# Short products of 32 weight columns in the dense stream, in place of three pairs of idle transposes

**Profiler page.** One profiled execution on the slowest core, in us unless ns is written; L12 is line 12 of the kernel. 1 busy time (PEld: TensorE's weight loads), 2 busy tenths in 40 slices (PEclk: granted clock), 3 DMA queues, 4 the chain that ended last, 5 costly groups with the idle time before them and its releaser, 6 DMA issues.

```text
span 975.0 us, 20507 instructions
## 1 busy us (share of the span) xinstructions
PE 965.2 (99%) x8299; PEld 949.9 (97%) x8299; DVE 686.2 (70%) x1060; ACT 535.6 (55%) x775; POOL 122.3 (13%) x81
## 2 busy tenths in 40 slices
PE   7999999999999999999999999999999999999998
PEld 7999999999999999999999999989999999999998
DVE  4767667477879968777676646596587588888752
ACT  6544454346558955455544555487565665455531
POOL 0111110000035000012111103300001022222100
PEclk9999999999999999999999999999999999999999
DMA  7766575555554545576655764344335354665762
GB/s 245 241 193 206 172 251 168 187 174 175 171 177 131 172 131 173 174 242 190 203 185 181 235 199 147 125 145 131 114 119 176 113 173 149 200 209 175 245 205 69
DMA packets 169085, 172.35 MB, mean 177 GB/s; under 512 B 5684, under 2 KB 166974, under 8 KB 168894
## 3 DMA queue, kind: packets, MB, share of 16 engines
q1 hardware_dynamic: 169006, 171.45, 55.3%
q10 hardware_dynamic: 16, 0.00, 0.0%
HBM read 170.39 MB, written 1.06 MB: 176 GB/s over the span
## 4 chain that ended last, share of the span: by engine, by line
PE 96%; DVE 2%; DMA 1%; ACT 0%; SPq 0%; issue 0%; DVEq 0%
PE acc L733 86%; PE part L779 1%; PE acc L779 1%; PE part L819 1%; DMA xraw<-in_x 1%; PE part L843 1%; DVE wl L473 1%; PE part L1127 1%; PE part L829 1%; PE part L1148 1%; DVE al L1923 0%; PE part L1327 0%; PE part L863 0%; PE part L1117 0%; PE part L1308 0%; PE part L942 0%
## 5 line engine op out<-in xcount | busy, mean ns | idle before, releaser
L454 ACT ACTIVATE wh<-raw 128x1024 fp32r<-128x1024 f32 (+2 forms) x292 | 317.4, 1112 | 272.9 <-PE acc L733 118.7
L473 DVE TENSOR_TENSOR wl<-raw,wh 128x1024 fp32r<-128x1024 f32 (+3 forms) x294 | 391.9, 1373 | 52.6 <-ACT wh L454 51.3
L733 PE MATMUL acc<-ah,wh 128*128 128x256 f32 x1520 | 424.8, 280 | 0.7 <-DVE al L1923 0.3
L733 PE MATMUL acc<-ah,wl 128*128 128x256 f32 x1520 | 420.7, 277 | 0.0
L733 PE MATMUL acc<-al,wh 128*128 128x256 f32 x1520 | 420.7, 277 | 0.0
L733 PEld LDWEIGHTS acc<-ah,wh 128*128 128x128 f32 x1520 | 285.2, 188 | 4.6 <-issue 3.4
L733 PEld LDWEIGHTS acc<-ah,wl 128*128 128x128 f32 x1520 | 285.4, 188 | 0.0
L733 PEld LDWEIGHTS acc<-al,wh 128*128 128x128 f32 x1520 | 285.2, 188 | 0.1
L2779 POOL TENSOR_TENSOR sil<-sil,rstd 128x512 f32<-128x512 f32 x33 | 61.5, 1865 | 307.4 <-ACT sil L1445 215.3
L733 PE MATMUL acc<-hh,wh 128*128 128x256 f32 x352 | 98.0, 278 | 0.0
L733 PE MATMUL acc<-hh,wl 128*128 128x256 f32 x352 | 97.8, 278 | 0.0
(11 more groups left out here) (443 smaller groups left out, 1527.2 us busy)
## 6 DMA issues: line engine op xcount, KB each, us to landing
raw<-in_ffn_w_up SPq DMA_DIRECT2D x33, 1024.0 KB, 5.3
raw<-in_ffn_w_down SPq DMA_DIRECT2D x24, 1408.0 KB, 6.4
raw<-in_w_in SPq DMA_DIRECT2D x33, 1024.0 KB, 5.3
raw<-in_ffn_w_gate SPq DMA_DIRECT2D x32, 1024.0 KB, 5.3
raw<-in_w_out SPq DMA_DIRECT2D x8, 1024.0 KB, 5.2
raw<-in_w_proj_attn SPq DMA_DIRECT2D x4, 1024.0 KB, 5.2
raw<-in_w_proj_mlstm SPq DMA_DIRECT2D x4, 1024.0 KB, 5.2
raw<-in_xa_w_kv SPq DMA_DIRECT2D x4, 1024.0 KB, 5.2
```

Of the source, the lines that this page charges most:

```text
L454: nc.scalar.activation(wh[:, slot, a * nw:b * nw], raw[:, slot, a * nw:b * nw], ACT.Copy).then_inc(S("w_hi"), 1)
L473: nc.vector.tensor_tensor(wl[:, slot, a * nw:b * nw], raw[:, slot, a * nw:b * nw], f(wh[:, slot, a * nw:b * nw]), SUB).then_inc(S("w_lo"), 1)
L733: ins = mm(dst, a, b, start=st and q == 0, stop=en_ and q == 2, skip_group_check=True)
```

**Old kernel.**

- median of 3 runs: 981.33 us (976.51, 981.33, 981.72)
- the profiled execution: 976.72 us, its span 975.0 us
- TensorE matmul busy: 965.2 us, 99%, 8299 instructions
- weight loads busy: 949.9 us, 97%
- VectorE, ScalarE, GpSimd busy: 70%, 55%, 13%
- chain that ended last: TensorE 96%, of it line 733 86%
- DMA: 172.35 MB, mean 177 GB/s

**Reference program.**

```python
def first_block(x, ...):
    h = rms_norm(x, ffn1_norm[l])
    x = x + FFN_RESIDUAL_WEIGHT * swiglu(h, ffn1_w_gate[l], ffn1_w_up[l], ffn1_w_down[l])
    h = rms_norm(x, mix_norm[l])
    z = h @ w_in[l] + b_in[l]
    ...
    x = x + merged @ w_out[l]          # window attention and mLSTM, gated
    h = rms_norm(x, ffn2_norm[l])
    x = x + FFN_RESIDUAL_WEIGHT * swiglu(h, ffn2_w_gate[l], ffn2_w_up[l], ffn2_w_down[l])
    return rms_norm(x, final_norm)

def second_block(x, mem, ...):
    proj = rms_norm_2(h, norm_mix[l]) @ w_in[l]
    ...                                 # gated linear attention and latent attention
    h = h + jnp.concatenate([o_gla, o_mla], axis=-1) @ w_out[l]
    ...                                 # cross attention on mem
    h = h + xo.reshape(b, s, XA_HEADS * XA_HEAD_DIM) @ xa_w_o[l]
    ...
    h = h + (jax.nn.silu(g_conv) * (fn @ ffn_w_up[l])) @ ffn_w_down[l]
    return h
```

**Change tried.** A parameter `narrow=(k, bank)` of `product` issues one product of the first 32 weight columns of block k with the 256 moving columns of the high part, ahead of that block's own products, into a bank that is not read before it is next written. It is used in the first written-out pass of each up projection, at two places of the down projections, and at four places of the mixers' dense layers. The three pairs of transposes are removed, and all three up projections now have two slabs written out ahead of a loop that starts at 2.

```diff
-            def two_transposes(bank):
-
-                if bank is Q[4]:
-                    pe.wait_ge(*signal("g1_ok", 1))
-                nc.tensor.transpose(bank[:, 0:124], ident[0:124, :], ident[0:124, 0:124])
-                nc.tensor.transpose(bank[:, P:P + 120], ident[0:120, :], ident[0:120, 0:120])
-
...
             def product(s, i, nk, n, xh, xl, k0=0, first=True, last=True, tokens=False,
-                        before=None, width=P, part=None, used=(1, 1), nw=256, c0=0):
+                        before=None, width=P, part=None, used=(1, 1), nw=256, c0=0, narrow=None):
...
                         if before is not None:
                             before(k)
+                        if narrow is not None and narrow[0] == k:
+                            mm(narrow[1][0:32, 0:T], wh[:, slot, k * nw + c0:k * nw + c0 + 32], xh[:, k0 + k, :],
+                               start=True, stop=True, skip_group_check=True)
...
-                    product(s + 1, 0, 8, n + 1, xh, xl, before=lambda k: (k == 4 and norm_spread(st), k == 6 and two_transposes(Q[4])))
+                    product(s + 1, 0, 8, n + 1, xh, xl, before=lambda k: k == 4 and norm_spread(st))
...
-                    product(s + k, 0, 8, n + k, xh, xl, before=normed_input(st) if k == 0 else
-                            (lambda j: j == 2 and two_transposes(Q[5])) if (name, k) == ("pm", 1) else None)
+                    product(s + k, 0, 8, n + k, xh, xl, before=normed_input(st) if k == 0 else None,
+                            narrow=(3, Q[5]) if (name, k) == ("pm", 0) else None)
...
-                first = 2 if st == "n8" else 1
-                for r in range(2 * first - 2):
+                for r in range(2):
                     pe.wait_ge(free_sem(n + r), (n + r - 2) // 2 + 2)
-                    product(s + r, 1, 8, n + r, ah, al, before=(lambda k: k == 2 and two_transposes(Q[5])) if r else None)
-                with pe.Fori(first, FP) as i:
+                    product(s + r, 1, 8, n + r, ah, al, narrow=(2, Q[5 if st == "n8" else 4]) if r == 0 else None)
+                with pe.Fori(2, FP) as i:
...
-                        product(s + 2 * q + r, 0, 11, n + q, hh, hl, k0=11 * r, first=r == 0, last=r == 1, tokens=tokens)
+                        product(s + 2 * q + r, 0, 11, n + q, hh, hl, k0=11 * r, first=r == 0, last=r == 1, tokens=tokens,
+                                narrow=(1, Q[0]) if (st, q, r) in (("n1", 0, 1), ("n3", 1, 0)) else None)
...
             for k in (2, 3):
                 open_acc(n + k)
-                product(s + k, 0, 8, n + k, ah, al)
+                product(s + k, 0, 8, n + k, ah, al, narrow=(2, Q[4]) if k == 2 else None)
...
-            product(s + 1, 0, 8, n + 1, ah, al, part=0, used=(0, 0))
+            product(s + 1, 0, 8, n + 1, ah, al, part=0, used=(0, 0), narrow=(1, Q[4]))
...
-                product(s + k, 0, 8, n + k, ah, al)
+                product(s + k, 0, 8, n + k, ah, al, narrow=(1, Q[4]) if k == 3 else None)
```

**Effect.** Change in run time: -0.39%.

The kernel after takes 975.21 us (median of 22 runs, 973.32 to 976.70), before 977.72 us (median of 22, 974.96 to 986.89). The ratio is 0.9961, 95% interval 0.9945 to 0.9977. More than the median, the spread changed: 9 of the 22 executions of before lie above 979 us, and none of the kernel after. The means are 979.01 and 975.04 us, 4.0 us apart.

The account below looks back on a forecast made before the run. The prediction took TensorE to bound the whole kernel. Against the profiled execution of 976.7 us it summed +1.2 - 0.7 - 1.7 - 0.3 to about 975.2 us, between 972.5 and 982.5 us.

Parts of the forecast that it names:

- The mechanism: In TensorE's dense stream, slow spacing of about 118 ns lasts until disturbed; a 32-column load restores 113 ns.
- a load that is cut short or delayed: In TensorE's stream, what the fast spacing was taken to need; a 32-column load was taken to be one.
- 1.2 us: Added cost of nine narrow products by the diff, each perhaps 0.12 to 0.15 us with the break it makes.
- The pairs' 0.7 us: Saving from removing three pairs of transposes, 0.23 us each.
- The second down projection from its third slab on: Down projection of the second feed-forward becomes fast there: some 390 products at 4.4 ns, 1.7 us gained.
- The 0.3 us for the other places: Gain from earlier resets of the spacing in the other places, 0.3 us.
- the level of before: Median of the kernel before, taken as 981.3 us, to fall to about 975.2 us.
- the chance of 0.60 for faster by over 0.5%: Chances for the whole kernel: faster by over 0.5% 0.60, within 0.5% 0.29, slower by over 0.5% 0.11.
- The source of the executions near 981 us: Second up projection, without a reset before its loop, left slow: about 1,010 products at 4.4 ns, 4.5 us.
- turn fast only at a chance gap: Second feed-forward in the profile before, said to have become fast only so; the change puts a narrow product there.
- The strongest way to the other side: If 32-column loads don't reset spacing, first and third up projections lose resets, 2 x 4.5 us: about 990 us.

**Why the prediction was right in its time and wrong in its size against before.**

**The main cause.** TensorE's dense stream of weight load and 256-column product runs at one of two spacings, 113.3 or 117.8 ns from start to start, both at the full granted clock, and keeps the one it has until it is disturbed. Breaks (other work, a gap of 50 to 60 ns between slabs) leave it at either. The change puts a product with few weight columns, and so a short weight load, behind nine breaks, and the stretches behind it run at 113 ns. That is the main cause of the shorter time. The number that shows it: with the nine products left out and nothing else changed, the kernel takes 986.92 us against 975.21 us (medians), all ten executions above 979 us, with 3,372 steps at 117.8 ns in the profile against 1,014. With the same nine products at the full 128 weight columns it takes 982.10 us, with 96 columns 975.18 us. So it is the smaller number of weight columns that does it; whether by the load, recorded 27 ns shorter with 96 columns, or by the fewer rows of the result, was not separated.

**The mechanism** was forecast so, from the two spacings in the profile before and from a pair of 124- and 120-wide transposes behind which the stream became fast. The pair was weak ground for it: its loads have all 128 columns, though they are recorded at 138 to 142 ns where a load of the stream takes 188, and, as shown below, a pair doesn't always work. But the mechanism holds. Over all profiles, products of 32 or 96 columns ended the slow spacing in 16 of the 16 places where they clearly met it, products of the full 128 columns in none of 4. The forecast took the fast spacing to need a load that is cut short or delayed. The second half was too much, as a delay can do either: a gap of 50 to 60 ns made the stream fast at 204.16 us in the kernel after, and slow at 448.42 us in the kernel without the product of the second up projection.

**The time,** 975.2 us forecast, is the measured 975.21 us. That it agrees so closely is luck, as errors met. The narrow product takes 0.113 to 0.117 us of the stream and not 0.12 to 0.15, so nine cost 1.0 and not 1.2 us. The pairs' 0.7 us stand, three times 0.23 us read from the profile before. The second down projection from its third slab on, to gain 1.7 us, went from 52.5 us (573.38 to 625.86) to 50.9 us (572.25 to 623.12), 1.6 us. The 0.3 us for the other places came to about 44 steps fewer at 117.8 ns, 0.2 us, which is within the uncertainty of the count. As for the second down projection, that it was slow in the profile before was a chance of that execution: it was fast in both other profiles that had no narrow product there. And of the 3.4 us between the two profiled spans 1.6 us lie in the wait for the input ahead of the dense work.

**The step that failed** is the level of before. The forecast of a fall from 981.3 us, and with it the chance of 0.60 for faster by over 0.5%, took the median of three executions for that of the kernel. Two of those three lie near 981.5 us; of 22 executions 9 are above 979 us, and the median is 977.72 us. So the fall is 2.5 us between the medians and not 6: 0.39% by the ratio, with the interval from 0.23% to 0.55%, and 4.0 us or 0.4% between the means.

**The source of the executions near 981 us** was half right. The prediction put them down to the second up projection, the only one without a pair of transposes, left slow for about 1,010 products, 4.5 us. With the narrow product of that one left out of the kernel after, six of twelve executions are at 979.0 to 980.1 us, where none of 22 was, and the mean rises by 2.5 us. In the profile 1,090 steps of this projection and of the first slabs of its down projection run at 117.8 ns, 4.9 us. But the pairs of transposes were taken as sure to end the slow spacing, and they aren't: of ten that met the slow spacing in the profiles (those that bring in the gains, of the same widths, among them), three left it. One such failure made the first up projection slow throughout, an execution of 980.07 us. With the product of the second up projection alone added to the kernel before, 5 of 12 executions were above 979 us, but three of those for time outside the core's span; by the spans it was two of twelve, and the mean fell by 0.9 us. The scatter of twelve executions doesn't tell this from the 2.5 us, nor from nothing.

The prediction also misread the profile before at this place, where it has the second up projection turn fast only at a chance gap. The gap is there, ahead of 447.82 us, but the starts are 0.11 us apart from 443.6 us on:

```profile
447.36 0.28 PE L733 MATMUL acc<-ah,wh 128*128 128x256 f32 x1
447.47 0.28 PE L733 MATMUL acc<-al,wh 128*128 128x256 f32 x1
447.58 0.28 PE L733 MATMUL acc<-ah,wl 128*128 128x256 f32 x1
447.82 0.38 PE L733 MATMUL acc<-ah,wh 128*128 128x256 f32 x1
```

The stream was fast ahead of the gap and stayed fast behind it. Seven profiles have a gap there, of 50 to 125 ns; the stream met it fast in all of them, and in one, that of the kernel after without this product, left it slow. So a gap at this place is what can make the stretch slow, not what rescued it.

How much of the 4.0 us comes from putting the surer product in the pairs' places isn't settled: with pairs put back in three places of the kernel after the mean was 975.90 us, 0.9 us more, which these runs can't tell from nothing, as before, run beside it, had a mean of 980.26 us and not 979.01. What the other new places, such as the mixers' dense layers, bring was not tried by itself.

**The strongest way to the other side,** that a 32-column load doesn't end the slow spacing, would have given about 990 us by the price of two up projections, 2 x 4.5 us, on top of 981.3 us. Its condition didn't come about with 32 columns. The kernel with nothing in those places takes 986.92 us, 9.2 us above the measured median of before. So the price was near, and the 990 us were high by the same level of before. The slow stretches of its profile are the two that the forecast named, the first up projection (1,044 steps, 4.7 us) and the third with its down projection (1,386 steps, 6.2 us).

The section "LDWEIGHTS (loading the stationary operand)" of the Trainium skill's page "TensorE: Matmul & The Clock Gate" gives the time of a weight load as its columns divided by 1.2 GHz. The recorded loads agree in slope: 108, 161 and 188 ns for 32, 96 and 128 columns, so 53 ns for 64 columns more and 27 ns for another 32. They don't agree in size: the division gives 27 ns for 32 columns, where 108 ns are recorded. Its section "Back-to-back issue gap" says that in a stream of loads and matmuls both set the spacing. The runs here agree, since the weight columns of one product decide between 113 and 118 ns while the moving columns stay at 256.

**What to carry to other kernels.**

In a stream bound by TensorE, compare the distance between starts in every long stretch, not the mean duration and not the busy share: a fast and a slow window here are both busy for 12.00 of 12.00 us, with products recorded at 276 and at 281 ns, 2% apart, and the slow one loses 4%. If two spacings show at the same clock, try one cheap product with fewer than 128 weight columns behind each break; it costs 0.11 us, and pays back after some 25 products. Take before's level from many executions when they fall into groups: here three were not enough, and a profile shows only the stretches that were slow in that one execution.

**What the runs showed that was not expected.**

- The spacing is a state that outlives its cause: 1,386 steps in a row at 117.8 ns in the kernel without extra products, some 1,470 at 113.3 ns in the kernel with pairs put back, across loop passes and changes of accumulator.
- One product with 96 weight columns, its load shorter by 27 of 188 ns, shifts a stream of 1,000 later products; a whole extra product with 128 columns doesn't.
- Not every break is chance. The 112 steps behind the last of the mLSTM's numerator products, at 365 to 371 us, are slow in all nine profiles, 0.5 us each time, and no extra product stands there.
- Pairs of 124- and 120-wide transposes, which load 128 weight columns and take 0.23 us a pair, ended the slow spacing in seven of ten cases; a single product with 96 weight columns, 0.11 us, in six of six. What inside TensorE holds the two spacings was not looked into, and stays open.
